# One planned stream for the read and the attention of a sparse-attention encoder block

## What was changed

Read and attention become one list of steps. A small scheduler (`Planner`) simulates the five queues with an assumed duration for each step, picks for each engine the next step, gives out the PSUM banks, and puts many copies out of PSUM on ScalarE or VectorE, whichever it finds free first; the engines then follow that order with semaphore waits. What the steps do changes too:

- Keys and values are expanded per head once, in the read (`kt`, `vx`); the queries of all tiles are projected in the read, stored to DRAM, and loaded per tile into a zero-padded layout (`qs`, `qp`).
- One step of attention has eight heads: logits transposed (keys on partitions), the mask added by two matmuls with the mask as the stationary operand, one exponential of 1024 columns, then eight matmuls in which the exponentials are the stationary operand and 65 columns (64 values and a one) move. Eight accumulators and their sums stand side by side, and VectorE divides (`nm`).
- The softmax bound per query is folded into the mask (`ab`, `bd`, `bm`, `fin`).
- The pooling is done by matmuls with a banded matrix, on the channels split in a bf16 part and its residual (`vh`, `vd`, `pd`, `pp`).
- The ReLUs of two heads are one instruction (`sr`); all counts (`ct`) stay on VectorE (`ACT_N = ()`).
- Conversions of expert weights are planned from 40 us on, one every 4.4 us (before: attention only, one every 5.6 us of the plan's clock).

```diff
+class Planner:
...
+    def run(self):
+        lags = {'PE': 0.30, 'ACT': 0.16, 'DVE': 0.14, 'POOL': 0.12, 'SP': 2.0}
...
+def front_plan():
...
+        add(('vmm', n), ('PE',), 1.73, rk + 4, [('ut', n)] + ([('vmm', n - 1)] if n else []), banks=many, at=arrive['slab'])
+        add(('vh', n), ('ACT',), 0.53, rk + 4, [('vmm', n)] + ([('pd', n - 2)] if n >= 3 else []))
+        add(('vd', n), ('DVE',), 0.63, rk + 4, [('vh', n)], frees=[('vmm', n)])
...
+            add(('pd', n), ('PE',), 0.7, rk + 6, [('vd', n), ('vd', n - 1)] + ([('pd', n - 1)] if n > 1 else []), banks=many,
+                at=arrive['more'])
...
+            for n in range(1, NIT + 1):
+                needs = [('bias', p), ('wid', p)] if n == 1 else [('mv', p, n - 1)]
+                if p >= 2 and n == 1:
+                    needs.append(('fin', p - 2))
+                add(('ct', p, n), ('ACT',) if n in ACT_N else ('DVE',), {'DVE': 0.28 + S * 0.00104, 'ACT': 0.42 + S * 0.000833}, rc + ACT_COUNT, needs)
+                add(('wg', p, n), ('POOL',), 0.33, rc - 60, [('ct', p, n)], lag=0.05)
+                add(('mv', p, n), ('POOL',), 0.38, rc - 60, [('wg', p, n)])
...
+            add(('lg', g), ('PE',), 0.87, ra, needs, banks=[(0, 1), (2, 3)])
...
+            add(('ex', g), ('ACT',), 0.98, ra, needs, frees=[('lg', g)])
...
+            add(('vl', 'a', g), ('PE',), 0.27, ra - 80, needs, banks=[(4, 5)] if c == 0 else None)
...
+    for i in range(N_CONV):
+        add(('cv', i), ('POOL',), 0.72, -1000, [('cv', i - 8)] if i >= 8 else [], at=CV_FROM + CV_EVERY * i, lag=4.0)
...
+ACT_N = ()
...
+SCORE_LEAD, SEARCH_LEAD = 60.0, 60.0
...
+CV_FROM, CV_EVERY = 40.0, 4.4
...
+                elif kind == 'lg':
...
+                    b0, b1 = claim(key)
+                    rep = mk_ap(neg_id, 0, [[pstep(neg_id), 128], [0, 4], [1, 128]])
+                    for bk in (b0, b1):
+                        pe.matmul(banks[bk], lhsT=mb2[p % 2][:, 128 * c:128 * c + 128], rhs=rep, start=True, stop=False)
+                    for m in range(4):
+                        o = banks[(b0, b1)[m // 2]][:, 256 * (m % 2):256 * (m % 2) + 256]
+                        last = pe.matmul(o, lhsT=kT[:, m, 128 * c:128 * c + 128], rhs=qpad[p % 2][:, 2 * m:2 * m + 2, :],
+                                         start=False, stop=(m % 2 == 1))
...
+                elif kind == 'vl':
...
+                    for h in range(8):
+                        o = banks[4 + h // 4][:, 65 * (h % 4):65 * (h % 4) + 65]
+                        last = pe.matmul(o, lhsT=pT[g % 3][:, h, :], rhs=vx[:, c, 65 * h:65 * h + 65],
+                                         start=(c == 0 and h % 4 == 0), stop=(c == last_c and h % 4 == 3))
...
+                    act.activation(out=pT[g % 3], in_=v3(doubles[BANKS_OF[('lg', g)][0] // 2][:, 0:1024], 128), func=AF.Exp,
+                                   scale=ATTN_SCALE).then_inc(exped.sem, 1)
...
+                    dve.tensor_scalar(out=mb2[p % 2][:, 0:PAD + S], in0=score3[p % 3][:, 0:PAD + S],
+                                      scalar1=mids[:, NIT:NIT + 1], scalar2=cq[:, p:p + 1],
+                                      op0=ALU.is_lt, op1=ALU.add).then_inc(found.sem, 1)
...
         def tensor_program(pe):
             w = Once(pe)
-            pe_read(pe, w)
-            pe_attend(pe, w)
+            pe_front(pe, w)
             pe_gates(pe, w)
```

More of the change, by code:

```diff
@@ L88, in chunks_of @@
     return [(c, min(c + w, S)) for c in range(0, S, w)]
[L91 to L94, removed]
+ORDER = [0] + list(range(1, NT, 2)) + list(range(NT - 2, 0, -2))
+PAD = 112
+W0 = T + PAD
 N_CONV = 3 * N_EXP
[L96 to L149, removed]
@@ L152, in score_items, with seen @@
+PAIR = {(0, 1): 0, (2, 3): 1}
+MISC, SUM, ACC = 6, 7, (4, 5)
+KT_CUTS = [(0, 128)] + [(128 + 512 * b, 640 + 512 * b) for b in range(4)]
+def seen(j):
+    return 16 + 128 * (j + 1)
 def score_items(p):
     return [(ch, c0, c1, pair) for ch, (c0, c1) in enumerate(chunks_of(ORDER[p])) for pair in range(4)]
[L156 to L160, removed]
@@ L163, in braid @@
[L163 to L208, removed]
-        else:
[L210 to L249, removed]
@@ new lines, with __init__, add, admit @@
+class Planner:
+    def __init__(self):
+        self.steps, self.after, self.left = {}, {}, {}
+    def add(self, key, engines, took, rank, needs=(), banks=None, frees=(), lag=None, at=0.0):
+        self.steps[key] = (engines, took, rank, banks, frees, lag, at)
+        self.left[key] = len(needs)
+        for n in needs:
+            self.after.setdefault(n, []).append(key)
+    def run(self):
+        lags = {'PE': 0.30, 'ACT': 0.16, 'DVE': 0.14, 'POOL': 0.12, 'SP': 2.0}
+        free = {e: 0.0 for e in lags}
+        bank_at, bank_by = {b: 0.0 for b in range(8)}, {b: None for b in range(8)}
+        held, chosen, order, done_at = {}, {}, [], {}
+        ready = {}
+        waiting = {e: set() for e in lags}
+        def admit(key):
+            engines, at = self.steps[key][0], self.steps[key][6]
+            ready.setdefault(key, {})
+            for e in engines:
+                waiting[e].add(key)
+        begin = {key: {} for key in self.steps}
+        for key, n in self.left.items():
+            if n == 0:
+                admit(key)
+        n_left = dict(self.left)
+        while len(order) < len(self.steps):
+            best = None
+            for e in waiting:
+                found, low = [], None
+                for key in waiting[e]:
+                    engines, took, rank, banks, frees, lag, at = self.steps[key]
+                    s = max(free[e], at, begin[key].get(e, 0.0), begin[key].get('', 0.0))
+                    pick = ()
+                    if banks is not None:
+                        options = [(max([bank_at[b] for b in o] + [s]), n, o) for n, o in enumerate(banks)
+                                   if all(bank_at[b] is not None for b in o)]
+                        if not options:
+                            continue
+                        s, _, pick = min(options)
+                    found.append((s, rank, key, pick))
+                    if low is None or s < low:
+                        low = s
+                if not found:
+                    continue
+                s, rank, key, pick = min((f for f in found if f[0] <= low + 0.06), key=lambda f: (f[1], f[0], str(f[2])))
+                if best is None or (s, rank) < (best[0], best[1]):
+                    best = (s, rank, key, pick, e)
+            assert best is not None, (len(order), [(k, n_left[k]) for k in self.steps if k not in done_at][:12], bank_by)
+            s, rank, key, pick, e = best
+            engines, took, rank, banks, frees, lag, at = self.steps[key]
+            took = took[e] if isinstance(took, dict) else took
+            end = s + took
+            free[e] = end
+            for x in engines:
+                waiting[x].discard(key)
+            for b in pick:
+                held.setdefault(key, []).append(bank_by[b])
+                bank_at[b], bank_by[b] = None, None
+            if pick:
+                chosen[key] = pick
+            out = end + (lags[e] if lag is None else lag)
+            for owner in frees:
+                for b in chosen[owner]:
+                    bank_at[b], bank_by[b] = out, key
+            order.append((s, key, e))
+            done_at[key] = end
+            for n in self.after.get(key, ()):
+                for x in self.steps[n][0]:
+                    t = end if x == e and lag is None else out
+                    if t > begin[n].get(x, 0.0):
+                        begin[n][x] = t
+                n_left[n] -= 1
+                if n_left[n] == 0:
+                    admit(n)
+        order.sort(key=lambda o: o[0])
+        self.done_at = done_at
+        self.end = max(done_at.values())
+        return [(key, e) for s, key, e in order], chosen, held, {key: s for s, key, e in order}
@@ new lines @@
+ACT_COUNT = 0.0
+ACT_N = ()
+EARLY = -190
+SCORE_LEAD, SEARCH_LEAD = 60.0, 60.0
+GEN_RANK = -140
+CV_FROM, CV_EVERY = 40.0, 4.4
+ITEMS = [(p,) + it for p in range(NT) for it in score_items(p)]
+SC_LAST = {p: max(n for n, it in enumerate(ITEMS) if it[0] == p) for p in range(NT)}
+STEPS = [(p, c) for p in range(NT) for c in range(ORDER[p] + 2)]
+LG_LAST = {p: max(g for g, (q, c) in enumerate(STEPS) if q == p) for p in range(NT)}
+LG_FIRST = {p: min(g for g, (q, c) in enumerate(STEPS) if q == p) for p in range(NT)}
@@ new lines, in build @@
+        w_q = carve_at('R1', 8192, BF16, [P, KC, 512])
+        vx = carve('R2', BF16, [P, 17, 520])
+        vx4 = vx.rearrange("p c (h e) -> p c h e", h=8)
+        vh = [carve_at('R2', 1024 * i, BF16, [P, 512]) for i in range(3)]
+        vl = [carve_at('R2', 3072 + 1024 * i, BF16, [P, 512]) for i in range(3)]
+        dtile = [carve_at('R2', 6144 + 1024 * i, BF16, [P, 4, 128]) for i in range(2)]
+        band = carve_at('R2', 8192, BF16, [P, 640])
+        wpool = carve_at('R2', 9472, BF16, [P, 4, 128])
```

(223 more changed lines are left out.)

1305 lines of the change are left out of this document (598 added, 707 removed).

## The program it belongs to

```python
u = rmsnorm(h, norm1_g)
q, c, iq, ik, iw, pv, gates = split(u @ w_in)        # 512 | 128 | 8x32 | 32 | 8 | 512 | 2x1024
c = rmsnorm(c, kv_norm_g)                            # shared latent, 128 wide
# mixer A, for each block of 128 queries, 8 heads of 64
score  = sum_h relu(iq_h @ ik.T) * iw_h              # over the admissible keys
sel    = top_k(score, 256)
logits = (q @ w_uk) @ c[sel].T * 64**-0.5
o      = softmax(logits) @ c[sel] @ w_uv
# mixer B, 4 groups of 128 channels, windows w = 2, 4, 8, 16
d_g    = trailing_mean_w(pv_g) - pv_g
pool   = (d_g @ w_pool_g) * pool_scale
merged = sig(gA) * (o @ w_ba) + sig(gP) * (pool @ w_bp)
h = h + merged @ w_out;  h = h + hier_moe(rmsnorm(h));  out = rmsnorm(h)
```

## Baseline

| what | value |
|---|---|
| time, median of 3 runs | 1364.12 us (1361.38 to 1368.37) |
| span of the profiled execution, slowest core | 1353.8 us |
| spans of the eight cores | 1338.6 to 1353.8 us |
| PE / DVE / ACT / POOL busy over the span | 76 / 57 / 54 / 38% |
| last matmul chain of attention to first gate matmul | 724.46 us |

### Profiler output for the unedited kernel

One profiled execution on the slowest core, in us unless ns is written; L12 is line 12 of the kernel. 1 busy time (PEld: TensorE's weight loads), 2 busy tenths in 40 slices (PEclk: granted clock), 3 DMA queues, 4 the chain that ended last, 5 costly groups with the idle time before them and its releaser, 6 DMA issues.

```text
span 1353.8 us, 22587 instructions; the slowest of 8 cores (1338.6 to 1353.8 us)
## 1 busy us (share of the span) xinstructions
PE 1023.9 (76%) x6493; PEld 549.9 (41%) x6606; DVE 773.8 (57%) x1267; ACT 737.6 (54%) x1382; POOL 509.5 (38%) x860
## 2 busy tenths in 40 slices
PE   2986677788888899999887999989637778878100
PEld 1653233333333344444443444435326556666000
DVE  3656477788997897776531343435762233323595
ACT  4934567678877888888873222236313343332243
POOL 1047566555544545556741000002114343442122
PEclk9998678899998999999998999999857898988655
DMA  9603344466765698886796302036227999998795
GB/s 199 135 1 52 51 67 75 78 95 93 95 94 88 101 106 103 112 104 108 95 133 130 53 1 32 1 106 220 81 70 226 313 320 308 343 292 273 235 335 217
DMA packets 72142, 187.50 MB, mean 139 GB/s; under 512 B 16697, under 2 KB 28473, under 8 KB 65872
## 3 DMA queue, kind: packets, MB, share of 16 engines
q0 software_dynamic: 49136, 87.35, 39.8%
q1 hardware_dynamic: 18272, 86.05, 20.2%
q10 hardware_dynamic: 4608, 12.58, 2.3%
HBM read 222.93 MB, written 88.08 MB: 230 GB/s over the span
## 4 chain that ended last, share of the span: by engine, by line
PE 47%; DMA 14%; issue 12%; DVE 11%; POOL 8%; ACT 6%; POOLq 0%; ACTq 0%; DVEq 0%; SPq 0%
PE ps L1265 8%; DMA R<-u_rows,R 7%; DVE R L1192 4%; DMA R<-y_rows 4%; PE ps L1739 4%; PE ps L997 3%; PE ps L1046 3%; PE ps L1055 3%; PE ps L1054 3%; PE ps L1756 3%; PE ps L1044 3%; PE ps L1617 2%; DMA R<-w_in 2%; PE ps L1259 2%; PE ps L1254 2%
## 5 line engine op out<-in xcount | busy, mean ns | idle before, releaser
L1192 DVE TENSOR_SCALAR_CACHE_REDUCE R<-R 128x272 bf16<-128x272 f32 (+14 forms) x240 | 336.5, 1422 | 82.4 <-POOL R L952 80.9
L1114 ACT ACTIVATE R<-ps,R 128x512 bf16<-128x512 f32 x304 | 209.2, 691 | 58.6 <-PE ps L1046 47.9
L1085 ACT ACTIVATE R<-ps 128x400 bf16<-128x400 f32 (+14 forms) x352 | 158.2, 513 | 23.8 <-PE ps L985 22.5
L949 POOL TENSOR_SCALAR R<-R 128x1 f32<-128x1 f32 x240 | 78.6, 327 | 176.0 <-DVE R L1192 173.3
L997 PE MATMUL ps<-R 128*128 128x400 bf16 (+14 forms) x352 | 104.0, 372 | 49.4 <-POOL R L882 35.2
L1054 PE MATMUL ps<-R 128*128 128x512 bf16 x294 | 113.8, 387 | 21.0 <-ACT R L1122 20.8
L1046 PE MATMUL ps<-R 128*128 128x512 bf16 x304 | 118.0, 388 | 2.7 <-issue 0.9
L1055 PE MATMUL ps<-R 128*128 128x512 bf16 x300 | 115.9, 386 | 1.9 <-ACT R L1122 1.4
L1265 PE MATMUL ps<-R 128*128 128x512 bf16 x504 | 115.6, 380 | 0.5
L1853 DVE COPY R<-ps 128x512 f32<-128x512 f32 x64 | 44.2, 690 | 124.3 <-PE ps L1756 124.1
L1284 DVE TENSOR_TENSOR R<-R,ps 128x512 f32<-128x512 f32 x64 | 43.9, 688 | 119.3 <-ACT R L1274 87.1
(11 more groups left out here) (205 smaller groups left out, 1832.5 us busy)
## 6 DMA issues: line engine op xcount, KB each, us to landing
R<-expert_bf SPq DMA_DIRECT2D x32, 1024.0 KB, 11.0
R<-x SPq DMA_DIRECT2D x32, 512.0 KB, 6.6
expert_bf<-w_eg POOLq DMA_DIRECT2D x32, 512.0 KB, 7.0
expert_bf<-w_eu POOLq DMA_DIRECT2D x32, 512.0 KB, 6.7
expert_bf<-w_ed POOLq DMA_DIRECT2D x32, 512.0 KB, 6.5
R<-expert_bf SPq DMA_DIRECT2D x32, 512.0 KB, 12.0
R<-y_rows SPq DMA_DIRECT2D x16, 1024.0 KB, 29.3
out<-R ACTq DMA_DIRECT2D x16, 512.0 KB, 11.2
```

What stands on the lines that cost most here:

```text
L1085: act.activation(out=rbuf[RBUF_OF[key]][:, 0:c1 - c0], in_=banks[bank_of[key]][:, 0:c1 - c0], func=AF.Relu).then_inc(free_act.sem, 1)
L1114: act.activation(out=pT[g % 4], in_=banks[bank_of[s]][:, 0:512], func=AF.Exp, scale=ATTN_SCALE, bias=negsh[:, p % 2:p % 2 + 1]).then_inc(f ...
L1192: dve.tensor_scalar(out=junk2[p % 2][:, 0:S], in0=score3[p % 3][:, 0:S], scalar1=mids[:, n - 1:n], scalar2=None, op0=ALU.is_ge, op1=ALU.ad ...
```

## Forecast, written ahead of the run

VectorE, about 500 us of work, was taken to bound read and attention: 130 + 405 / 0.87 + 10 gives about 606 us, 118 earlier; 1364 - 118 = 1246, with contention 1250 us, range 1200 to 1310.

## On the chip

New time over old: 0.9924, so faster.

The changed kernel takes 1351.4 us (median of 10 runs, 1344.26 to 1355.57) beside 1362.75 us for the kernel before on the same chip: ratio 0.9924, 95% interval 0.9899 to 0.9948. The profiled span is 1343.7 us. In some runs the cores of one die are slower at a lower granted clock, as in a second run of the last experiment (1328.15 us); ratios and comparisons leave such runs out.

A forecast was written before the change was run, and what follows sets the result against it.

The forecast's parts named there:

- the forecast gain: Whole kernel: overlap in read and attention ends the front 118 us earlier, 1364 to 1246, then 1250 with contention.
- The step that failed first: contention, priced at 4 us: Read and attention: a little contention from the earlier weight conversions moves the time from 1246 to 1250 us.
- The second step: VectorE's work done early: Read and attention: VectorE has done 95 us of work by 130 us and runs at 87% from there.
- the forecast 606 us: End of read and attention: 130 + 405 / 0.87 + 10 for the tail, about 606 us, 118 us earlier.
- The stages behind the front: Gates, routing and experts: their instructions stay, so their 630 us were left as they are.
- The wide exponential: Attention on ScalarE: 304 exponentials of 691 ns become 152 of twice the width, an estimated 1.05 us each.
- the counts: Read and attention on VectorE: it keeps its 240 counts, 336 us.
- VectorE's work in the front: Read and attention: loses some 85 us, gets about as much back, so about 500 us of work stays.
- the fullest engine of attention: Read and attention: VectorE, still with about 500 us of work, becomes the limit.
- The forecast's way to a slower time: Attention: 109 ns weight loads put TensorE behind plan, VectorE waits, front about 740 us, time 1380; chance of slower 0.10.

The follow-up runs named there:

- the last experiment: Changed kernel with late conversions, three instead of 96, shortened pooling-channel and query projections, and the planner told 0.25 us instead of 1.73 for them: 1262.07 us.

## Looking back

### Why the prediction was wrong, though its direction was right

**The main cause.** The change took work from every engine, from VectorE the least, and still gained only 10 us. About half of the missing gain went to transfers: the change put the 96 weight conversions, begun earlier and planned closer together, and a new trip of the queries through DRAM onto the same transfer engines at the same time. With 93 of the 96 conversions left out, the changed kernel took 1280.41 us (one run) beside 1354.75 for the kernel before, that is 64 us under its own level of about 1344.5 on that chip, and its front (read and attention together) ended at 655 us instead of 714. The same omission in the kernel before gained 16 us (ratio 0.9876, 0.9834 to 0.9917). So the conversions took 48 of the 103 us between the forecast gain and the measured one, as the difference of these two.

**How they cost it.** In the changed kernel eight conversions are issued within 10 us in the middle of the read; a load of x behind them lands after about 20 us, two stores of the queries after 14 and 30, and the mask of the first query tile, with which attention starts, is ready at 238 us. It is ready at 192 us when the conversions begin only after the stores. During attention a load of a tile's queries, 64 KB, takes a median 16.1 us (236 to 560 us) where it takes 2.4 us without conversions; VectorE waits 17.6 us for such loads in all, and two of them, of 23.6 and 22.7 us, stand on the chain that ended last. The Trainium skill (DMA: Bandwidth & Descriptors, section "Issuing engines are not separate DMA queues") says that transfers started by any engine run on the same 16 DMA engines and interleave. The trace agrees: conversions started by GpSimd slow loads started by SyncE, with those 16.1 us beside 2.4.

**Moving them was no cure.** With the conversions begun only after the last store of the queries, the first mask came 46 us earlier but the front ended only 9 us earlier, and the time was 1335.8 us (about 1344.5 without the move): VectorE then stood 45 us before loads of the queries. Spaced wider as well, 5.6 us instead of 4.4 in the plan, those loads took 3.9 us and the front ended at 671.5 us, but the last conversions then stood ahead of the gates' weights until 732 us, and the time stayed at 1338.18 us. An estimate of the room: at 112 GB/s, the rate with the transfer engines at 0.99, the 512 KB of one conversion take about 4.7 us, more than the planned 4.4, and 96 of them fill some 450 us of a front of 600 to 700.

**The step that failed first: contention, priced at 4 us.** The forecast had the front end at 606 us, and went from 1246 to 1250 us for "a little contention from the earlier weight conversions"; no row gave that price. Leaving 93 of them out measured it: the front ended 59 us earlier, at 655 us instead of 714. In the kernel before, the same omission moved the end of the front by 10 us, so 49 of the 59 are the change's. Both signs were there before: transfer engines at 0.76 to 0.81 in the second half of the old front, and a planned spacing that the change cut from 5.6 to 4.4 us.

**The second step: VectorE's work done early.** The forecast had VectorE 95 us into its work at 130 us and at 87% from there, so 147 us done by 190. Even without the 93 conversions it had done 65 us by 130 and 92 by 190, and the front ended at 655 us instead of 606. From 240 to 600 us its rate was 90%, a little better than forecast. Part of the late start is shown. With about 49 us (by the plan's durations) of TensorE's projections left out of the read as well, the front ended only 8 us earlier, since VectorE stood in single rounds of the second tile's search, 1.65 us for 0.57 us of work, ahead of the copies of the values and keys that attention waits for. With the order planned anew for this shorter read it ended 12 us earlier still, at 635 us, and VectorE had done 107 us by 190. The other 29 us of the 49 stay open. The traces show one place to look: with the conversions out, VectorE waited 21.7 us, from 117 to 139 us, for the first index scores, while TensorE worked on the projections of the indexer's queries and keys, which no run shortened; 20.1 us of that wait stayed with the shorter read. What it costs was not measured. This second step, 49 us, and the 59 us of the first make up the way from the forecast 606 us to the measured 714.

**What was right.** The stages behind the front kept their 630 us. The wide exponential took 1.026 us against an estimate of 1.05, the counts 332.7 us (336.5 before), VectorE's work in the front came to 488 us against 500, and with the conversions out VectorE was the fullest engine of attention, 90% busy from 240 to 600 us.

**The forecast's way to a slower time did not occur.** It feared that each step with eight 65-column products would wait for eight weight loads of 109 ns. The chain has 16 such products, two steps, in 0.52 us, so a step takes 0.26 us, where the planner assumed 0.27. TensorE's granted clock did fall, from 0.99 to 0.83 between 310 and 660 us, with PE busy 80% of that stretch instead of 89%. It did not set the pace there: without the 93 conversions VectorE was 90% busy from 240 to 600 us at a clock of 0.82. What the clock of 0.60 from 190 to 240 us of that run cost, with VectorE at 68%, was not separated.

### What to carry to other kernels

Before work of the engines is taken out, look whether the transfers beside it leave room: a stage that gets shorter has less time for the same background traffic, and a small load on the path pays for it with its latency. A time in a static plan orders a queue and does not pace it where the engine has nothing else to wait for (eight transfers planned 4.4 us apart went out within 10 us), so background transfers there need a wait of their own. At the other end, what the same queue must issue next, here the gates' weights, comes after the last of them. Repeat the omission in the kernel before: only the difference between the two is the change's.

### What the runs showed of the hardware

- A 64 KB load that lands in 2.4 us with the conversions left out took a median 16.1 us, and up to 23.6 us on the chain, beside conversions of 512 KB that kept the transfer engines at 0.96 of the time (236 to 560 us). With the wider spacing, at 0.60 (240 to 600 us), it took 3.9 us. A conversion landed in about 15 us instead of the 7 of the kernel before, and the total rate was 110 to 112 GB/s.
- The 1216 weight loads (128x128) for 65-column products fill 50.4 us of busy time, 41 ns each, though the mean length of one is 98 ns: they overlap. The 512 loads of the earlier trace rows for products of 128 columns fill 36.8 us, 72 ns each, with a mean length of 109 ns.
